# Attention softmax: a negated row bound from the mask pass, and the copy of the mixed values on VectorE

## What was changed

The mask pass now computes the negated masked scores and the smallest of them, starting from the negated sink (window) or a large constant. That is the negated bound itself, and the operation that made it from `top` is gone. The exponential takes its input with a scale of -1 and waits for each head's mask pass. The copy of the mixed values of unit u-3 out of PSUM leaves ScalarE's turn u, where it stood between the copy of the flipped half and the exponentials, and becomes the first operation of VectorE's turn u. The order of TensorE's work is the same.

```diff
         @block.scalar
...
-                v = u - WEIGH + 1
-                if 0 <= v < N:
-                    act.wait_ge(weighed, v + 1)
-                    if v >= 2:
-                        act.wait_ge(o_turned, v - 1)
-                    act.activation(o_turn[:, v % 2, :], mixed_ps[:, 0:P], ACT.Copy).then_inc(o_copied, 1)
                 if u < N:
                     b, r = units[u][0], u % STATS
-                    act.wait_ge(bounded, u + 1)
                     if u >= PROBS // 2:
                         act.wait_ge(flipped_ps, 2 * (u - PROBS // 2) + 2)
                     pair, n = units[u][1], b.keys + b.window
                     for h in range(2):
+                        act.wait_ge(added, 2 * u + h + 1)
                         act.activation(probs[:, (2 * u + h) % PROBS, 0:n],
                                        raw[:, 2 * pair + h, NEAR_KEYS - b.keys:NEAR_KEYS - b.keys + n],
-                                       ACT.Exp, bias=neg_top[:, r, h:h + 1],
+                                       ACT.Exp, bias=neg_top[:, r, h:h + 1], scale=-1.0,
                                        accum_out=sums[:, r, h:h + 1]).then_inc(exped, 1)
...
         def _(dve):
...
-            dve.tensor_copy(raw[:, :, NEAR_KEYS:], sink[:].unsqueeze(2)).then_inc(negated, 1)
+            dve.wait_ge(negated, 1)
+            dve.tensor_copy(raw[:, :, NEAR_KEYS:], neg_sink[:].unsqueeze(2)).then_inc(negated, 1)
             dve.wait_ge(negated, 2)
             for u in range(STEPS):
+                v = u - WEIGH + 1
+                if 0 <= v < N:
+                    dve.wait_ge(weighed, v + 1)
+                    if v >= 2:
+                        dve.wait_ge(o_turned, v - 1)
+                    dve.tensor_copy(o_turn[:, v % 2, :], mixed_ps[:, 0:P]).then_inc(o_copied, 1)
...
                         if b.window:
                             add = band[:, b.mask_at:b.mask_at + b.keys]
+                            above = neg_sink[:, 2 * pair + h:2 * pair + h + 1]
                         else:
                             add = bias[:, b.number % BIASES, 2 * pair + h, 0:b.keys]
+                            above = 3.0e38
                         dve.tensor_tensor_reduce(out=raw[:, 2 * pair + h, NEAR_KEYS - b.keys:NEAR_KEYS],
-                                                 in0=score[(2 * u + h) % SCORES][:, 0:b.keys], in1=add, scale=1.0, scalar=-3.0e38,
-                                                 op0=ALU.add, op1=ALU.max,
-                                                 accum_out=top[:, r, h:h + 1]).then_inc(added, 1)
-                    dve.wait_ge(added, 2 * u + 2)
-                    if b.window:
-
-                        mine = neg_sink[:, 2 * pair:2 * pair + 2]
-                        dve.scalar_tensor_tensor(out=neg_top[:, r, :], in0=top[:, r, :], scalar=-1.0, in1=mine,
-                                                 op0=ALU.mult, op1=ALU.min).then_inc(bounded, 1)
-                    else:
-                        dve.tensor_scalar(neg_top[:, r, :], top[:, r, :], -1.0, None,
-                                          ALU.mult).then_inc(bounded, 1)
+                                                 in0=score[(2 * u + h) % SCORES][:, 0:b.keys], in1=add, scale=-1.0, scalar=above,
+                                                 op0=ALU.add, op1=ALU.min,
+                                                 accum_out=neg_top[:, r, h:h + 1]).then_inc(added, 1)
```

More of the change, by code:

```diff
@@ L722, in attend @@
         o_turn = sb("at_o_turn", [P, 2, P])
-        top, neg_top, sums, rden = (sb(f"at_{n}", [P, STATS, 2]) for n in ("top", "neg_top", "sums", "rden"))
+        neg_top, sums, rden = (sb(f"at_{n}", [P, STATS, 2]) for n in ("neg_top", "sums", "rden"))
         v_near = sb("at_v_near", [P, V_SLOTS, PAIRS * P])
@@ L746, in attend @@
         added = sem("at_added")
-        bounded = sem("at_bounded")
         exped = sem("at_exped")
```

## What the kernel has to compute

```python
def _window_attention(q, k, v, sink):          # 8 heads, 64 wide; 128 queries see 3 x 128 keys
    s = einsum('bnqhgd,bnkhd->bnhgqk', qb, kw) * HEAD_DIM ** -0.5
    s = where(valid, s, NEG_INF)
    m = maximum(max(s, axis=-1), sb)           # sb: one sink per head
    p = exp(s - m)
    denom = sum(p, axis=-1) + exp(sb - m)
    return einsum('bnhgqk,bnkhd->bnqhgd', p / denom, vw)

def _neighbourhood_attention(q, k, v, rpb):    # 8 heads, 64 wide; keys of a 2-D neighbourhood
    s = einsum('brjchd,bjkhd->bhjrck', qb, kb) * scale + bias
    s = where(valid, s, NEG_INF)
    return einsum('bhjrck,bjkhd->brjchd', softmax(s), vb)
...
x = x + concat([_rmsnorm(oa), _rmsnorm(ob)]) @ w_out
x = x + _expert_choice_ffn(_rmsnorm(x), ...)   # 16 experts
```

## Where the time went without the edit

| What | Value |
|---|---|
| median of 3 timed runs | 2489.37 us (2487.44 to 2490.45) |
| the profiled execution's own time: its span | 2487.5 us |
| busy share of that span: PE, DVE, ACT | 98%, 68%, 59% |
| mean granted TensorE clock | 0.990 |
| 440 to 460 us, inside the attention stage: PE, DVE, ACT busy | 19.89, 18.26, 17.54 of 20.00 us; clock 1.00 |

### Its profile

The page is one execution under the profiler, slowest core; times in us unless marked ns, Lnnn a source line. Parts: engine busy times, 40 slices in busy tenths (PEclk is TensorE's granted clock), DMA queues, the critical chain, the costliest instruction groups (busy, mean ns, idle before and its releaser), DMA issues.

```text
span 2487.5 us, 43182 instructions
## 1 busy us (share of the span) xinstructions
PE 2439.4 (98%) x16395; PEld 2179.2 (88%) x16395; DVE 1682.0 (68%) x2528; ACT 1456.9 (59%) x2050; POOL 165.6 (7%) x172
## 2 busy tenths in 40 slices
PE   9999999999879999999999999999999999999997
PEld 7888867777679989899998989899998989999896
DVE  6455288964776767676666767676676767666677
ACT  4332188877655656555565665556565655656574
POOL 0000000000010101101010101101010110101010
PEclk9999999999989999999999999999999999999998
DMA  7353245354376767767676766767676776767696
GB/s 252 124 178 111 62 162 194 117 193 143 122 274 221 261 231 250 244 239 258 229 252 224 257 229 251 253 230 254 224 259 224 258 237 244 247 233 251 230 323 222
DMA packets 104550, 545.29 MB, mean 219 GB/s; under 512 B 11344, under 2 KB 19920, under 8 KB 54800
## 3 DMA queue, kind: packets, MB, share of 16 engines
q1 hardware_dynamic: 97072, 518.19, 59.2%
q0 software_dynamic: 7392, 25.96, 4.5%
HBM read 503.21 MB, written 40.89 MB: 219 GB/s over the span
## 4 chain that ended last, share of the span: by engine, by line
PE 69%; DVE 1%; DMA 1%; ACT 0%; issue 0%; POOL 0%; SPq 0%; DVEq 0%; ACTq 0%
PE ex_gate_ps L2050 16%; PE ex_up_ps L2050 16%; PE ex_gate_ps L2052 7%; PE ex_up_ps L2052 7%; PE ex_down_ps L2065 2%; PE ex_down_ps L2069 2%; PE ex_down_ps L2066 2%; PE ex_down_ps L2067 2%; PE ex_down_ps L2070 2%; PE ex_up_ps L2070 2%; PE ex_up_ps L2067 2%; PE ex_up_ps L2066 2%; PE ex_up_ps L2065 2%; PE ex_up_ps L2069 2%; DMA fi_x<-acc_scratch 1%
## 5 line engine op out<-in xcount | busy, mean ns | idle before, releaser
L1886 DVE TENSOR_TENSOR ex_w_lo<-ex_w,ex_w_hi 128x2048 fp32r<-128x2048 f32 x384 | 879.6, 2291 | 440.7 <-ACT ex_w_hi L1782 437.3
L1782 ACT ACTIVATE ex_w_hi<-ex_w 128x2048 fp32r<-128x2048 f32 x384 | 733.4, 1910 | 209.7 <-PE ex_down_ps L2070 106.8
L2050 PE MATMUL ex_gate_ps<-ex_xt,ex_w_hi 128*128 128x384 f32 x2048 | 591.8, 359 | 0.8 <-DVE ex_xt L1892 0.8
L2050 PE MATMUL ex_up_ps<-ex_xt,ex_w_hi 128*128 128x384 f32 x2048 | 592.1, 359 | 0.0
L2052 PE MATMUL ex_up_ps<-ex_xt,ex_w_lo 128*128 128x192 f32 x2048 | 512.7, 250 | 0.0
L2052 PE MATMUL ex_gate_ps<-ex_xt,ex_w_lo 128*128 128x192 f32 x2048 | 512.7, 250 | 0.0
L2052 PEld LDWEIGHTS ex_gate_ps<-ex_xt,ex_w_lo 128*128 128x128 f32 x2048 | 391.1, 191 | 0.6
L2052 PEld LDWEIGHTS ex_up_ps<-ex_xt,ex_w_lo 128*128 128x128 f32 x2048 | 391.2, 191 | 0.0
L2050 PEld LDWEIGHTS ex_gate_ps<-ex_xt,ex_w_hi 128*128 128x128 f32 x2048 | 384.5, 188 | 1.6 <-issue 1.0
L2050 PEld LDWEIGHTS ex_up_ps<-ex_xt,ex_w_hi 128*128 128x128 f32 x2048 | 384.5, 188 | 0.0
L1804 ACT ACTIVATE ex_up_low<-ex_up_ps 128x384 f32<-128x384 f32 x128 | 62.8, 491 | 208.0 <-PE ex_up_ps L2052 208.0
(11 more groups left out here) (312 smaller groups left out, 4029.5 us busy)
## 6 DMA issues: line engine op xcount, KB each, us to landing
ex_w<-in_w_experts SPq DMA_DIRECT2D x384, 1024.0 KB, 4.8
pj_w<-in_w_in SPq DMA_DIRECT2D x54, 512.0 KB, 3.7
pj_xr<-in_xt SPq DMA_DIRECT2D x12, 512.0 KB, 5.7
o_scratch<-ld_out SPq DMA_DIRECT2D x24, 256.0 KB, 4.3
at_bias<-in_near_bias SPq DMA_DIRECT2D x4, 1536.0 KB, 8.7
q_p<-in_x SPq DMA_DIRECT2D x12, 512.0 KB, 4.4
acc_scratch<-k_p SPq DMA_DIRECT2D x12, 512.0 KB, 5.4
h_scratch<-q_p SPq DMA_DIRECT2D x12, 512.0 KB, 3.0
```

Source lines behind the costliest of these rows:

```text
L1782: act.activation(w_hi[:, c % SLOTS, :], w[:, c % SLOTS, :], ACT.Copy).then_inc(hi_w, 1)
L1886: dve.tensor_tensor(w_lo[:, c % SLOTS, :], w[:, c % SLOTS, :], w_hi[:, c % SLOTS, :].bitcast(F32), ALU.subtract).then_inc(lo_w, 1)
L2050: nc.tensor.matmul(out[:, b, 0:2 * CAP], w_hi[:, slot, f], xt[:, k, :, :].rearrange("p h c -> p (h c)"), start=k == 0, stop=False)
```

## Forecast, written ahead of the run

The prediction took VectorE to bound the attention stage before, and a VectorE-TensorE loop after: 3.37 us a turn, mean 1.94 to 3.08, 108 us more, less a little for TensorE's emptier pipeline, giving 2594 us, range 2564 to 2626.

## Timing with the edit

New time over old: 1.0497, so slower.

The changed kernel takes 2612.01 us (median of 5 runs, 2606.63 to 2621.60) against 2489.37 us. The ratio is 1.0497, with a 95% interval of 1.0485 to 1.0510: 5% slower. The profiled execution spans 2619.8 us, at a mean granted clock of 0.977 (before: 0.990).

What follows compares the result with a forecast made beforehand.

Steps and rivals of the forecast that it cites:

- VectorE sets the pace before, almost without idle time: Attention stage before the change: VectorE is the limit, with 2.08 us per unit of 384 keys between flipped copies.
- The sum for the changed kernel: One attention turn: 1.60 us to the weighing's end, about 0.2 copy, 1.57 mask passes to flipped copy; together 3.37 us.
- The copy at the head closes a loop: Attention stage: VectorE's turn waits for TensorE's weighing, which needs VectorE's previous flipped copy; 3.37 us against 2.08 to 2.12.
- 1.60 us from the end of the flipped copy to the copy of the mixed values: Attention loop: TensorE's flips, output turn and weighing take 1.60 us after VectorE's flipped copy, read from the old trace.
- a TensorE with an emptier pipeline: Attention stage, before the flips: TensorE finds its pipeline emptier, which may give back a few hundredths of a us a unit.
- About 0.2 us for the copy: Head of VectorE's attention turn: copying the mixed values costs about 0.2 us, judged by ScalarE's 0.28 us, less overlap.
- 1.57 us from the first mask pass to the flipped copy's end: VectorE's part of the attention loop: 1.77 us before, less about 0.2 for the bound and the wait ahead of it.
- The mean turn scales from 1.94 to 3.08 us: Mean over 96 attention units, scaled in proportion to the 384-key turn: 1.14 us more each.
- sum of 108 us: Whole attention stage: 95 x 1.14 us of added turn time, by which everything after attention starts later.
- The rival that was named: Attention stage: weighing done before VectorE's turn head, copy costs what the bound gave; about 2485 us; chance of faster 0.03.

## Looking back

### Why the time was foreseen, and which terms of the sum were off

The main cause of the loss is the wait at the head of VectorE's turn, not the work there. With the copy at the end of the turn on the same engine the kernel took 2486.1 us; with it at the head, 2612.0 us. The idle time of VectorE ahead of the copy was 1.0 us in the one and 144.7 us in the other. In the words used here, TensorE in each turn transposes probabilities (the flips) and an earlier output (the output turn) and multiplies probabilities and values (the weighing); VectorE's flipped copy takes half of the transposed probabilities out of PSUM.

- **VectorE sets the pace before, almost without idle time.** This held in part: it was busy 18.26 of the 20 us from 440 to 460 us and waited 13.3 us for scores ahead of its mask passes in the whole stage. But TensorE's records show it busy 19.89 us of the same 20, and with some 14 us less for VectorE to do, the copy staying on ScalarE, the kernel gained only 5.8 us. VectorE was not the only limit. The sum for the changed kernel doesn't hang on this.
- **The copy at the head closes a loop: flipped copy, flips, output turn, weighing, copy of the mixed values, two mask passes, flipped copy.** This held, and two runs show it: the loop opens when the copy moves to the end of the turn, and shrinks by 0.54 us a turn (3.50 to 2.96 us) when TensorE weighs ahead of its flips. On ScalarE the wait for the weighing took 19.3 us in the whole stage; on VectorE it takes 144.7 us, as TensorE's next flips need VectorE's next flipped copy. The Trainium skill, page "Perfetto Trace Analysis", section "Tensor Engine Instruction (MATMUL, LD_WEIGHTS)", says that "ACT/DVE/GPSIMD are strict FIFO"; the trace agrees, as VectorE sat idle in each of the 96 waits ahead of this copy and started no mask pass there.
- **1.60 us from the end of the flipped copy to the copy of the mixed values.** Measured in a turn of the changed kernel: 344.21 - 342.61 = 1.60 us. That a TensorE with an emptier pipeline would give back a few hundredths did not come about.
- **About 0.2 us for the copy.** Held: the next mask pass starts 0.21 us after the copy's start.
- **1.57 us from the first mask pass to the flipped copy's end, that is 1.77 less 0.2 for the missing bound.** This term was mis-sized. In window units of 384 keys it measured 1.69 us (first mask pass at 344.42, end of the flipped copy at 346.11): the mask pass that starts from the sink, read per partition, takes 609 ns where 552 were, twice in each of 48 units, 48 x 2 x 57 ns = 5.5 us in all. So the new bound gave only 0.08 us a turn there (3.58 us with the copy moved but the bound left as an operation of its own, 3.50 us with both changes), and 0.19 us in units of 288 keys, whose pass starts from a constant.
- **The mean turn scales from 1.94 to 3.08 us.** This came out too low. By the fastest run, at a clock of 0.989, it is 1.94 + (2606.6 - 2489.4) / 95 = 3.17 us; in the profiled run, at 0.977, it is (638.9 - 321.3) / 95 = 3.34 us.
- **The clock was not in the sum.** It is granted at half in parts of the stage, and a turn of 288 keys then takes 4.32 us and not 3.22. The runs go from 2606.6 us at a mean clock of 0.989 to 2621.6 us at 0.977; the median, at 0.985, holds 5 us of this.

So the forecast of 2594 us missed 2612 us by 18 us. An estimate of the shares: about 5 us of the clock and 9 us of the turn (0.09 us x 95, of which 5.5 us are the dearer mask pass), the rest being the 3 us that the forecast took off its own sum of 108 us for TensorE's emptier pipeline. The remaining 3 to 4 us of the turn lie in the scaling by proportion or in what the fastest run, too, loses by the clock; they were not told apart. The rival that was named, that the weighing would be done before VectorE reached the head of its turn, is what the order with the copy at the end makes true, and the kernel is then at 2486 us, as that rival had it.

The two halves of the change pull apart. The bound by itself is a gain of 5.8 us, 0.9978 (0.9968 to 0.9988): with the copy left on ScalarE the kernel took 2483.9 us. The copy by itself at the head took 2645.9 us, against 2612.0 us for both; by the turns' lengths at full clock the bound saves 13 us inside the ring, and the rest of that difference goes with the clock, 0.959 to 0.976 in the runs of the one and 0.977 to 0.989 in those of the other.

### What to carry to other kernels

Before an operation is moved to another engine, write down where in that engine's turn its input becomes ready, and follow the input back: if it starts from the same engine's previous turn, a place ahead of that point turns two overlapping engines into a ring. The price of the ring can be read beforehand from the old trace, as the time from the engine's own result to the moved operation's start: 1.60 us there, and 1.60 us in the changed kernel. A nearly full engine can still take the work if it stands where its input is ready: VectorE, busy 18.26 of 20 us before and relieved of the bound's operation, took the copy at the end of its turn for 2.2 us.

### What the runs showed of the hardware

- The mask pass of VectorE takes 57 ns more when its start value is read per partition than when it is a constant (474 against 417 ns at 256 keys, 609 against 552 ns at 384). Passes that start from a constant kept their time in the changed kernel (450 against 454 ns in the median). The same 57 ns at both sizes points to a cost per instruction and not per element.
- TensorE's clock fell to 1.2 GHz for some 17 and 58 us of the changed kernel's attention stage. Its matmuls' records show it busy 1.92 of 2.00 us just before the first fall, 1.68 of 2.00 us just before the second, and 10.00 of 10.00 us from 420 to 430 us, at half clock. Both kernels with the copy at the head and a wait of 1.41 us a turn, with and without the new bound, have such long falls in this stage; the one whose TensorE weighs ahead of its flips, with a wait of 0.86 us, has none. TensorE's records don't tell them apart: from 340 to 360 us, at full clock, they show it busy 17.90 of 20.00 us in the changed kernel and 18.25 us in the one with the shorter wait. Nor does a fall need this wait: the kernel before has one behind the attention stage, with 0.50 granted from 676 to 680 us, after TensorE was busy 2.54 of the 4.00 us from 670 to 674 us. The Trainium skill, page "TensorE: Matmul & The Clock Gate", section "A second HAM failure mode: psum-queue depth-cycling", tells of a bf16 kernel that cycles through PSUM banks, whose TensorE idles briefly and often between groups of matmuls and goes back and forth between the two clocks; the changed kernel's clock goes back and forth too, with 1.00, 0.50 and 1.00 again between 416 and 440 us. That the waits cause the fall was not tried by itself, for example by filling them with idle matmuls, and it stays open.
